# Layer 0's u and v product: the sample tile in float32 from the landed weights, first of the five tiles

## The diff under test

The sample tile becomes the first of the five (`UV_AT`). Its columns are copied to `x_samples` in float32 by VectorE when x is turned, and its product is `sample_product` from the landed `raw` quarters, so a `raw` buffer of these weights is given back only after both the low part was made and the sample product has read it. ScalarE's gelu for it is four instructions, one for each column group. The store of its v rows is issued inside the loop, and ScalarE waits for it before it writes that buffer again. In what follows the loop, the tile that is mixed, gated and turned last is now tile 3 with 128 rows, not the sample tile.

```diff
--- before.py
+++ after.py
@@ -73,6 +73,7 @@
         return P if t < LASTT else NS
 
     TILE_AT = tuple(range(LASTT - 1)) + (LASTT, LASTT - 1)
+    UV_AT = (LASTT,) + tuple(range(LASTT))
 
     def tile_at(tag, n):
 
@@ -114,7 +115,7 @@
 
     def plan_rows(name, w, quarters=range(4), split=True):
         for q in quarters:
-            if name[:-1] in ("wout", "wo"):
+            if name[:-1] in ("wout", "wo") or name == "wuv":
                 ROWS[(name, q)] = len(ROWS)
             plan((name, q), split, (lambda q: lambda s: [(s.rearrange("p (k n) -> p k n", k=2),
                  w[256 * q:256 * q + 256, :].rearrange("(k p) n -> p k n", p=P))])(q))
@@ -211,10 +212,10 @@
             continue
         if u[0] == "unit":
             key = u[1]
-            ring_release.append(("rows_used", ROWS[key] + 1) if key in ROWS else
-                                ("lo_made", SPL[key] + 1) if key in SPL else ("plain_used", PLAIN[key] + 1))
+            ring_release.append([(name, table[key] + 1) for name, table in (("rows_used", ROWS), ("lo_made", SPL), ("plain_used", PLAIN))
+                                 if key in table])
         else:
-            ring_release += [("lo_made", MOE_SPL[u[1]] + j + 1) for j in range(6 * EXPERTS)]
+            ring_release += [[("lo_made", MOE_SPL[u[1]] + j + 1)] for j in range(6 * EXPERTS)]
 
 
     SHARED = {}
@@ -241,9 +242,9 @@
                         ("only", ("q{}_only", "prob{}_only"))):
         share(name, [(part.format(l), 1) for l in range(DEPTH) for part in parts])
     for event in ("tr", "hi", "lo"):
-        share("columns_" + event, [(f"{stage}_{event}", MT if stage in ("mem", "mem2") else TILES)
-                                   for stage in ("mem", "x", "out0", "o0", "mem2", "moe0", "out1", "o1")
-                                   if stage != "mem2" or event != "lo"])
+        share("columns_" + event, [(f"{stage}_{event}", MT if stage in ("mem", "mem2") else 1 if stage == "xs" else TILES)
+                                   for stage in ("mem", "x", "xs", "out0", "o0", "mem2", "moe0", "out1", "o1")
+                                   if (stage != "mem2" or event != "lo") and (stage != "xs" or event == "lo")])
     share("kv_mm", [("kv_mm", MT), ("kv2_mm", MT)])
     for event in ("mv", "rstd"):
         share("norm_" + event, [(f"{stage}_{event}", TILES) for stage in ("v", "out0", "o0", "moe0", "c", "out1", "o1", "moe1")])
@@ -432,6 +433,7 @@
             return rows_of.rearrange("p c (h n) -> p c h n", h=HEADS)
 
         gated_samples = area(7402, G4 * NS, "p (k n) -> p k n", k=G4)
+        x_samples = area(7402 + G4 * NS, KC * NS, "p (k n) -> p k n", k=KC)
         att_samples = area(9472, HD // P * P, "p (c n) -> p c n", c=HD // P)
 
         LAST_ORDER = (LASTT,) + tuple(range(LASTT))
@@ -447,6 +449,8 @@
 
         def sample_columns(tag, k):
 
+            if tag == "uv":
+                return x_samples[:, k, :]
             if tag == "out0":
                 return gated_samples[:, k, :] if k < G4 else pz[:, k - G4, cols(LASTT)]
             if tag == "out1":
@@ -470,8 +474,8 @@
         def wait_release(eng, i, shift=0):
 
             if i >= RING:
-                name, value = ring_release[i - RING]
-                eng.wait_ge(sig(name), value + shift)
+                for name, value in ring_release[i - RING]:
+                    eng.wait_ge(sig(name), value + shift)
 
         def cache_tile(key):
 
@@ -511,6 +515,10 @@
 
             if t == LASTT:
                 eng.wait_ge(sig("split_used"), SPL[(name, quarters_of(name)[-1])] + 1)
+            elif tag == "uv" and t == 0:
+                eng.wait_ge(sig("rows_used"), ROWS[(name, quarters_of(name)[-1])] + 1)
+            elif tag == "uv":
+                eng.wait_ge(sig("uv_mm"), t)
             else:
                 eng.wait_ge(sig(tag + "_mm"), past(tag + "_mm") + t + 1)
 
@@ -542,8 +550,8 @@
 
         MIX_BANK, POOL_BANK = 4, 6
 
-        def gated_bank(t):
-            return 5 if t < LASTT else POOL_BANK
+        def gated_bank(n):
+            return 5 if n < LASTT else POOL_BANK
 
         PE_TAPS = range(TAPS_C - 12, TAPS_C)
         TAPS_BANK = 2
@@ -709,6 +717,8 @@
 
                 for q in quarters_of(name):
                     w = raw[RAW[(name, q)] % RING]
+                    if tag == "uv":
+                        pe.wait_ge(sig(f"raw_landed{RAW[(name, q)] % RING}"), LANDED[RAW[(name, q)]])
                     for kk in range(2):
                         for g in range(4):
                             at = kk * 1024 + 256 * g
@@ -847,28 +857,31 @@
 
             pe.wait_ge(sig("z_copied"), 4)
 
-            def mix(t):
-                m = rows(t)
-                pe.wait_ge(sig("v_row"), past("v_row") + t + 1)
-                if t == 0:
+            def mix(n):
+                tile = UV_AT[n]
+                m = rows(tile)
+                pe.wait_ge(sig("v_row"), past("v_row") + n + 1)
+                if n == 0:
                     pe.wait_ge(sig("ws_masked"), 1)
-                if t == LASTT:
+                if tile == LASTT:
                     pe.wait_ge(sig("wss_landed"), 16 * NB)
-                if t:
-                    pe.wait_ge(sig("gated"), t)
+                if n:
+                    pe.wait_ge(sig("gated"), n)
                 for g in range(G4):
-                    w = wsT[:, g, :] if t < LASTT else wsS[:, g, :]
-                    mm = pe.matmul(ps[0:m, MIX_BANK, g * P:(g + 1) * P], w, uv[t % 2][0:m, 512 + g * P:512 + (g + 1) * P],
+                    w = wsT[:, g, :] if tile < LASTT else wsS[:, g, :]
+                    mm = pe.matmul(ps[0:m, MIX_BANK, g * P:(g + 1) * P], w, uv[n % 2][0:m, 512 + g * P:512 + (g + 1) * P],
                                    start=True, stop=True)
                 mm.then_inc(sig("mixed"), 1)
 
-            def gated_columns(t):
-                m = rows(t)
-                pe.wait_ge(sig("gated"), t + 1)
-                if t:
-                    pe.wait_ge(sig("a_lo"), t if t < LASTT else t - 1)
+            def gated_columns(n):
+                m = rows(UV_AT[n])
+                pe.wait_ge(sig("gated"), n + 1)
+                if n == 1:
+                    pe.wait_ge(sig("a_hi"), 1)
+                elif 1 < n < LASTT:
+                    pe.wait_ge(sig("a_lo"), n - 1)
                 for g in range(G4):
-                    mm = pe.transpose(ps[:, gated_bank(t), g * P:g * P + m], uv[t % 2][0:m, g * P:(g + 1) * P], ident[0:m, 0:m])
+                    mm = pe.transpose(ps[:, gated_bank(n), g * P:g * P + m], uv[n % 2][0:m, g * P:(g + 1) * P], ident[0:m, 0:m])
                 mm.then_inc(sig("a_tr"), 1)
 
             def pooled_product(g):
@@ -894,7 +907,11 @@
             for t in range(TILES):
                 if t >= 2:
                     pe.wait_ge(sig("uv_gelu"), t - 1)
-                row_product("uv", t, rows(t), cols(t), t % 2, "wuv", t == 0, t == LASTT)
+                if t == 0:
+                    pe.wait_ge(sig("xs_lo"), past("xs_lo") + 1)
+                    sample_product("uv", "wuv", 0)
+                else:
+                    row_product("uv", t, P, cols(UV_AT[t]), t % 2, "wuv", t == 1, t == LASTT)
                 if t == 0:
                     last_rows_of_z()
                 else:
@@ -913,9 +930,9 @@
                 elif t == 1:
                     pe.wait_ge(sig("b_copied"), past("b_copied") + G4)
                     gated_columns(LASTT)
+                    pe.wait_ge(sig("a_lo"), LASTT - 1)
+                elif t == 2:
                     pe.wait_ge(sig("a_lo"), LASTT)
-                elif t == 2:
-                    pe.wait_ge(sig("a_hi"), TILES)
 
             def pooled_ready(t):
                 pe.wait_ge(sig("b_hi"), t + 1)
@@ -928,7 +945,7 @@
                             pe.wait_ge(sig("uv_gelu"), TILES)
                         elif t < LASTT:
                             pooled_ready(t)
-                        pe.wait_ge(sig("a_hi"), t + 1)
+                        pe.wait_ge(sig("a_hi"), UV_AT.index(t) + 1)
                         if t < LASTT:
                             pe.wait_ge(sig("a_lo"), t + 1)
                     else:
@@ -1487,7 +1504,9 @@
 
             def gated_hi(t):
                 act.wait_ge(sig("a_tr"), t + 1)
-                act.activation(xhi[:, 0:G4, cols(t)] if t < LASTT else gated_samples, ps[:, gated_bank(t), :].rearrange("p (g n) -> p g n", g=G4)[:, :, 0:rows(t)],
+                tile = UV_AT[t]
+                act.activation(xhi[:, 0:G4, cols(tile)] if tile < LASTT else gated_samples,
+                               ps[:, gated_bank(t), :].rearrange("p (g n) -> p g n", g=G4)[:, :, 0:rows(tile)],
                                ACT.Copy).then_inc(sig("a_hi"), 1)
 
             for t in range(TILES):
@@ -1501,7 +1520,14 @@
                     act.wait_ge(sig("a_tr"), t - 1)
                 else:
                     act.wait_ge(sig("ws_copied"), past("ws_copied") + 1)
```

(28 more changed lines are left out.)

## What the kernel has to compute

```python
def mixer_ab(x, pool_hist, positions, w_in, ln_v_g, ln_v_b, w_s, b_s, w_pool, pool_scale, w_out):
    h = jnp.einsum('ntd,de->nte', x, w_in)          # d = 1024
    ua = jax.nn.gelu(h[..., :2 * D_A])              # D_A = 512: u and v
    u = ua[..., :D_A]
    v = layer_norm(ua[..., D_A:], ln_v_g, ln_v_b)   # v of the samples is an output too
    z = h[..., 2 * D_A:]
    a_out = spatial_gate(u, v, w_s, b_s)            # u * (causal w_s @ v + b_s), in chunks
    pooled, new_hist = multi_scale_pool(z, pool_hist, positions)
    b_out = pooled (by groups) @ w_pool * pool_scale
    y = jnp.einsum('nte,ed->ntd', jnp.concatenate([a_out, b_out], axis=-1), w_out)
    return y, v, new_hist
```

## The kernel as it stood

| what | value |
|---|---|
| time, median of three | 1625.68 us |
| profiled execution, span | 1623.2 us |
| TensorE matmul busy | 1462.0 us (90%) |
| VectorE busy | 1090.3 us (67%) |
| ScalarE busy | 704.2 us (43%) |
| GpSimd busy | 245.7 us (15%) |
| chain that ended last: TensorE, VectorE, DMA | 47%, 22%, 15% |
| u and v loop with its neighbours, 97.3 to 164.4 us | granted clock 1.00 |

### One profiled run, no edit

One profiled execution on the slowest core, in us unless ns is written; L12 is line 12 of the kernel. 1 busy time (PEld: TensorE's weight loads), 2 busy tenths in 40 slices (PEclk: granted clock), 3 DMA queues, 4 the chain that ended last, 5 costly groups with the idle time before them and its releaser, 6 DMA issues.

```text
span 1623.2 us, 21739 instructions
## 1 busy us (share of the span) xinstructions
PE 1462.0 (90%) x8409; PEld 1184.2 (73%) x8409; DVE 1090.3 (67%) x1346; ACT 704.2 (43%) x648; POOL 245.7 (15%) x318
## 2 busy tenths in 40 slices
PE   7899999999599999998989987998895999999985
PEld 5787788867477777775479966797673777777762
DVE  3526671456598888894759996703556788888955
ACT  3423121422377777762132123213313677777740
POOL 1100120001112222221400012200011112221213
PEclk9999999999799999999989999999996999999998
DMA  9620174242589999997762101552624699999984
GB/s 333 230 71 1 33 258 186 101 160 104 201 317 352 348 350 355 347 343 280 239 196 79 52 1 41 185 185 85 250 100 177 238 344 341 357 349 366 355 318 166
DMA packets 107042, 356.74 MB, mean 220 GB/s; under 512 B 12441, under 2 KB 42169, under 8 KB 90049
## 3 DMA queue, kind: packets, MB, share of 16 engines
q1 hardware_dynamic: 87952, 312.89, 53.0%
q0 software_dynamic: 15456, 38.98, 6.7%
q10 hardware_dynamic: 3553, 3.73, 0.7%
HBM read 343.33 MB, written 28.72 MB: 229 GB/s over the span
## 4 chain that ended last, share of the span: by engine, by line
PE 47%; DVE 22%; DMA 15%; issue 8%; ACT 6%; POOL 1%; DVEq 0%; SPq 0%; ACTq 0%; POOLq 0%
PE ps L701 15%; DMA raw<-in_w_gate_dram 12%; PE ps L1149 8%; PE ps L730 7%; DVE wlo L2039 7%; PE ps L1290 3%; ACT whi L1600 3%; DVE xlo L1809 3%; PE ps L749 2%; DVE wlo L1806 2%; PE ps L1002 2%; PE ps L980 2%; DVE arena L2356 2%; PE ps L955 2%; DVE gb L2356 1%
## 5 line engine op out<-in xcount | busy, mean ns | idle before, releaser
L2039 DVE TENSOR_TENSOR wlo<-raw,whi 128x2048 fp32r<-128x2048 f32 x192 | 435.4, 2285 | 83.0 <-ACT whi L1600 82.8
L1600 ACT ACTIVATE whi<-raw 128x2048 fp32r<-128x2048 f32 x192 | 367.2, 1916 | 157.2 <-DMA raw<-in_w_down_dram 102.7
L1149 PE MATMUL ps<-whi,xhi 128*128 128x512 f32 x768 | 291.2, 406 | 33.8 <-issue 20.8
L1149 PE MATMUL ps<-wlo,xhi 128*128 128x512 f32 x768 | 284.7, 398 | 0.0
L1149 PE MATMUL ps<-whi,xlo 128*128 128x512 f32 x768 | 284.0, 397 | 0.0
L1149 PEld LDWEIGHTS ps<-whi,xhi 128*128 128x128 f32 x768 | 144.0, 191 | 72.0 <-issue 37.7
L1149 PEld LDWEIGHTS ps<-wlo,xhi 128*128 128x128 f32 x768 | 146.2, 190 | 34.6
L1149 PEld LDWEIGHTS ps<-whi,xlo 128*128 128x128 f32 x768 | 146.5, 191 | 32.7
L1806 DVE TENSOR_TENSOR wlo<-raw,whi 128x2048 fp32r<-128x2048 f32 x48 | 108.5, 2286 | 63.4 <-ACT whi L1424 63.3
L1809 DVE TENSOR_TENSOR xlo<-ps,xhi 128x1024 fp32r<-128x1024 f32 (+2 forms) x108 | 107.2, 994 | 61.6 <-ACT xhi L1429 24.6
L701 PE MATMUL ps<-whi,xhi 128*128 128x512 f32 (+1 forms) x400 | 130.4, 408 | 9.7 <-DVE wlo L1806 6.4
(11 more groups left out here) (349 smaller groups left out, 2047.4 us busy)
## 6 DMA issues: line engine op xcount, KB each, us to landing
raw<-in_w_gate_dram SPq DMA_DIRECT2D x66, 1024.0 KB, 8.7
raw<-in_w_up_dram SPq DMA_DIRECT2D x66, 1024.0 KB, 7.3
raw<-in_w_down_dram SPq DMA_DIRECT2D x64, 1024.0 KB, 7.1
raw<-in_w_k_dram SPq DMA_DIRECT2D x8, 1024.0 KB, 7.6
raw<-in_w_v_dram SPq DMA_DIRECT2D x8, 1024.0 KB, 10.4
raw<-in_w_q_dram SPq DMA_DIRECT2D x8, 1024.0 KB, 9.5
whi_rows<-in_cache_mem_k_dram SPq DMA_DIRECT2D x8, 1024.0 KB, 5.0
raw<-in_w_o_dram SPq DMA_DIRECT2D x8, 1024.0 KB, 6.7
```

What stands on the lines that cost most here:

```text
L1149: mm = pe.matmul(ps[:, bank + half, :], x[:, k, :], w[s][:, at:at + 512], start=(k == 0 and n == 0), stop=(k == 2 * k_unit - 1 and n == 2))
L1600: act.activation(whi[s % RING][:, :], raw[r % RING][:, :], ACT.Copy).then_inc(sig("hi_made"), 1)
L2039: dve.tensor_tensor(wlo[s % RING][:, :], raw[r % RING][:, :], whi[s % RING][:, :].bitcast(F32), ALU.subtract).then_inc(sig("lo_made"), 1)
```

## Timing with the edit

New time over old: 0.9958, so close to no change.

The changed kernel takes 1619.37 us, the median of 20 executions (1615.01 to 1628.38); 20 executions of the kernel before have a median of 1625.88 us (1618.67 to 1632.13). The ratio is 0.9958 with a 95% interval of 0.9943 to 0.9974, so the change saves 6.5 us by the medians, and between 4.2 and 9.3 us by the interval (1625.88 times 1 less its ends). The forecast was 1618.5 us, 0.9 us from the median.

What follows compares the result with a forecast made beforehand. TensorE was taken to bound the stage of the change. Its product would save 11.08 - 3.66 = 7.4 us, of which 7.3 us would reach the end nearly whole, giving 1618.5 us, range 1615.8 to 1621.8.

Steps and rivals of the forecast that it cites:

- The size of the saving: u and v loop, TensorE: the sample tile's product falls from 11.08 to 3.66 us, saving 7.4 us, all on the chain.
- such losses, for a transpose group: Loop's end: gating the full tile last makes a transpose group perhaps 0.1 us longer.
- What stays between the loop and the output stage: After the loop's last product: the 4.2 us to the output product stay, though the last tile is now full.
- The copy of the sample columns: VectorE: copying the sample columns takes some 0.3 us, in a gap.
- The low weights: VectorE makes the last until 101.4 us; the full product starts near 101.9 us and needs them only at its last quarter.
- The low part that moved to the output stage: One low part moves to VectorE's second residual, where 5.11 us of idle time follow.
- The early store: The store is issued some 20 us before the tile buffer is written again.
- Whether the gain reaches the end: The 7.3 us reach the end nearly whole; a smaller loss: the transfer-paced expert stage absorbs two or three us.
- The rival: Sample tile's product: column groups do not overlap, 24.3 us, 13 us more, kernel 1639 us; any slower outcome had 0.02.

Runs made afterwards that it cites:

- the second set: The changed kernel as it is, run again beside the kernel before on the same chip: 1619.38 us beside 1624.86 us, ratio 0.9956 (0.9941 to 0.9970).

## Afterwards

### Why the prediction was right, and where it was off

**The main cause.** In layer 0's u and v loop TensorE is never free for long (65.1 us of matmuls in 67.1 us), and the sample tile's product, split into three float32r products, was 11.08 us of it. Made in float32 on four column groups it takes 3.66 us. From the first product of the loop to the first of the output stage it was 67.07 us and is 59.97 us, 7.10 us less, and the kernel's median fell from 1625.88 to 1619.37 us, by 6.5 us (4.2 to 9.3 by the interval). With the new order but the old split product the same stretch was 67.46 us and the kernel no faster than before (1628.53 us beside 1624.86, ratio 1.0007, 0.9989 to 1.0025), so the shorter product is what brings the gain. The four column groups are what makes it shorter: the same float32 matmuls on one group took 14.00 us.

**The size of the saving.** The prediction took 11.08 - 3.66 = 7.4 us from the same product in the output stage and expected 7.3 us at the end. The product did take 3.66 us. The five products of the loop together gave back 7.4 us (11.34 + 4 x 11.08 = 55.66 us before, 3.66 + 11.10 + 11.09 + 11.28 + 11.10 = 48.23 after), and the loop 7.10: the short mixing and pooling products after the first full tile take 0.99 and 1.12 us, where 0.89 and 0.92 us stood before, and that is nearly all of the 0.3 us between. The prediction had 0.1 us for such losses, for a transpose group. They come with the order: with the tile first but the old split product the two took 0.99 and 1.12 us too. The 1618.5 us forecast stand 0.9 us under the median measured.

**What stays between the loop and the output stage.** It was said that 4.2 us would remain after the last product, though this is now a full tile; they did, 4.22 us in both kernels, as the splits still follow the last tile's product quarter by quarter and the gelu takes 1.02 us on 128 rows where it took 1.00 on 32.

**The small costs.** The copy of the sample columns takes 0.41 us (0.3 was said) in a gap of VectorE. The low weights were said to be in time for the first full product, and they were, done at 102.87 us against a start at 103.45; both came some 1.5 us later than forecast, as the loop began 1.5 us later in that execution. The low part that moved to the output stage shortened VectorE's idle time there from 5.11 to 4.45 us and cost nothing. The transposes of the tile gated last take 0.44 us instead of 0.36, as said. The early store is issued at 108.72 us, 21.3 us before its buffer is written again; some 20 were said.

**Whether the gain reaches the end.** It was said to reach it nearly whole. From the output stage to layer 0's first expert product it took 268.2 us before and 268.3 after, so that all of it is there at that point, counted from the loop's start. Of the rest, the traces can't tell so finely: two profiles of the same changed kernel took 325.4 and 327.8 us over the experts of layer 0. The medians of two sets say 6.5 and 5.5 us, with intervals that hold 7.1. Ahead of the loop single executions scatter as well: the product there took 24.29 us in one profile of the changed kernel and 25.61 us in the other, at a granted clock of 1.00 and 0.83 from 70 to 80 us, and 24.31 us in the one profile of the kernel before. So it stays open whether the experts, or a cost ahead of the loop, keep back a part of the 7.1 us; the lower end of the second set's interval, 4.9 us, leaves room for 2.2.

**The rival was priced wrongly.** The strongest way to a slower kernel, column groups that don't overlap, was put at 24.3 us for the product and 1639 us for the kernel, from 64 records times the 0.379 us of one. Each float32 matmul leaves two records, and they overlap: on one column group, 64 of them took 14.00 us, 0.22 us each. With all 32 matmuls on one column group the product took those 14.00 us in two kernels with two orders of the sums, and the kernel 1629.05 us beside 1624.86 and 1627.5 us beside 1626.38. A price for it without overlap was to be had from the attention's score product, 3.46 us for eight float32 matmuls of 256 columns, which makes 13.8 us for 32. The Trainium skill, TensorEngine Tiling (Array Packing), "Overview", gives up to 4 times for a dimension of at most 32; the traces show 14.00 / 3.66 = 3.8 times.

**What the prediction left out.** It did not say why the tile has to come first. With the same 3.63 us product left in the last place the kernel took 1630.76 us beside 1624.86, slower than before (ratio 1.0031, 1.0013 to 1.0048): the weights that the product reads filled all four buffers of the ring until it had read them, the output weights were issued only from 151.9 us on, the chain waited 10.4 us for them, and the stretch from the loop's first product to the output stage's became 70.62 us. In the changed kernel the ring is held only until 102.5 us, the output weights are issued from 99.9 us on, and the first of them is wanted at 146.3 us.

### What to carry to other kernels

A float32r product with 32 stationary columns cost as much here as one with 128, so where three split products would be made of it, one float32 product on four column groups side by side is worth pricing: float32 alone lost (14.0 us against 11.1), and the four column groups won (3.7 us). Put such a product where its unsplit weights have just landed and the next ones are not yet wanted, since it holds the landing buffers until it has read them. Price a set of overlapping instructions by the length of the whole set, never by the count of records times the length of one.

### What the runs showed of the hardware beyond that

- Column groups overlap nearly fully for float32: 32 matmuls of 256 columns with 32 stationary columns took 3.66 us on four groups and 14.00 us on one, 0.44 us each, reading weights from buffers that transfers had filled. A float32r matmul of 512 columns costs 11.1 / 48 = 0.23 us, with 32 stationary columns as with 128.
- The granted clock falls at places that differ between executions of one kernel: in two profiles of the changed kernel it was 1.00 and 0.83 from 70 to 80 us. With the order alone changed it was 0.63 of full speed from 168 to 172 us and lengthened one product from 11.4 to 12.9 us. TensorE had been as busy before it as in the kernel before, where the same product ran at 1.00: busy without a gap for the 55 us up to the end of the loop's last product in both, and idle for 1.99 and 1.98 us just before the product in question. With the product in the last place TensorE had waited 6.54 and 4.30 us and ran at 0.50, its 1.2 GHz level, for the next 5.3 us. Single executions of one kernel lie up to 15 us apart here (1619.49 to 1634.49 us in 35 of the kernel before), and a saving of 7 us in one stretch is seen in them only by that stretch or by medians of many; how much of the scatter is the clock's was not measured.
